# The conditioning projection of a two-layer transformer moved from full float32 products to weights split into two fp32r parts

## What was changed

Units of `w_ada` become ordinary split units. ScalarE writes `whi` and VectorE `wlo` for each of the 48, with three extra pairs of buffers for the first eight. The vector operand is split too: `silu4` holds two columns of rounded values and two of remainders. TensorE now multiplies this 4-column operand by `whi` and then `wlo` for each of the eight row blocks, 16 fp32r matmuls into 4 output rows, and turns the result with two transposes. ScalarE copies 8 instead of 4 columns, and VectorE adds the two halves (`mods4`) in `modulation`. Inside the attention the split for a later side job is put behind the ScalarE copy, and on VectorE ahead of `combine`. The numbering of the units is shifted, and a weight slot is released when its split is done and no longer when its job is.

```diff
...
-    loads = [("ada", win(w_ada[0], UW * a)) for a in range(8)]
+    loads = [("s", win(w_ada[0], UW * a)) for a in range(8)]
     loads += [("s", win(w_in_even[0], c0)) for c0 in EVEN_STARTS]
     for here in jobs:
-        loads += [("ada", win(w_ada[a // 24], UW * (a % 24))) for kind, a, _ in here if kind == "ada"]
+        loads += [("s", win(w_ada[a // 24], UW * (a % 24))) for kind, a, _ in here if kind == "ada"]
     loads += [("s", win(w_out_even[0], UW * u)) for u in range(4)]
...
+        whi += [place(f"first_whi{i}", [P, KT, UW], F32R, C + 16 * KB * i) for i in range(3)]
+        wlo += [place(f"first_wlo{i}", [P, KT, UW], F32R, C + 16 * KB * i + 8 * KB) for i in range(3)]
+
...
         gate = place("gate", [P, 2, D], F32)
+        mods4 = place("mods4", [P, 96, 4], F32, G)
         S2 = at[0]
...
         rt2 = place("rt2", [P, UW], F32, S2 + 11 * KB)
-        modrow = [place("modrow0", [P, UW], F32, S2 + 10 * KB), place("modrow1", [P, UW], F32, S2 + 11 * KB)]
+        modrow = [place("modrow0", [4, UW], F32, S2 + 10 * KB), place("modrow1", [4, UW], F32, S2 + 11 * KB)]
         krT = place("krT", [32, TOK], F32)
...
         silu = place("silu", [P, KT, 2], F32)
-        silu32 = place("silu32", [P, KT, 32], F32, G)
+        silu4 = place("silu4", [P, KT, 4], F32R)
         sexp = place("sexp", [P, 2 * KT], F32)
...
-        W_IN0, W_OUT0, W_FF0 = 0, 8, 12
+        W_IN0, W_ADA, W_OUT0, W_FF0 = 8, 16, 56, 60
         W_IN1 = W_FF0 + 32
...
         raw_of_unit = [r for r, l in enumerate(loads) if l[0] in ("s", "ff")]
-        raw_of_ada = [r for r, l in enumerate(loads) if l[0] == "ada"]
-        R_OUT0 = raw_of_unit[W_OUT0]
+        ada_unit = lambda a: a if a < 8 else W_ADA + a - 8
         bias_raw = [r for r, l in enumerate(loads) if l[0] == "bias"]
...
                     sp.wait_ge(s_mx, s_first_[1, 32 + 8 * bias_raw.index(r) + 7] + 1)
-                elif loads[r][0] == "ada":
-                    sp.wait_ge(s_job, job_index["ada", raw_of_ada.index(r), 0] + 1)
                 else:
...
                         slot_free(r - 2)
-                    if r == R_OUT0 + 2:
+                    if r == W_OUT0 + 2:
...
-        def raw_slot(r):
-
+        def wslot(w):
+
+            return (2, 3, 4, 1, 0, 2, 3, 1)[w] if w < 8 else w % 2
+
+        def unit_before(w):
+
+            if w < 10:
+                return {5: 0, 6: 1, 7: 3, 8: 4, 9: 7}.get(w)
+            return w - 2
+
+        def raw_slot(w):
+            r = raw_of_unit[w]
             return first_raw[r] if r < 6 else raw[r % 2]
...
                         for mt in range(2):
-                            last = pe.matmul(bank(7)[:, UW + 2 * mt:UW + 2 * mt + 2],
-                                             modrow[before % 2][:, P * mt:P * mt + P], group_sum,
-                                             start=True, stop=True)
+                            last = pe.transpose(bank(7)[:, UW + 4 * mt:UW + 4 * mt + 4],
+                                                modrow[before % 2][0:4, P * mt:P * mt + P], ident[0:4, 0:4])
                     if kind == "ada":
-                        r = raw_of_ada[a]
-                        wait_raw(pe, r)
+                        w = ada_unit(a)
+                        pe.wait_ge(s_lo, w + 1)
                         for k in range(KT):
-                            rows_ = slice(32 * (k % 4), 32 * (k % 4) + 32)
-                            last = pe.matmul(ps[rows_, 512 * 7:512 * 7 + UW], silu32[:, k, :], raw_slot(r)[:, k, :],
-                                             start=(k < 4), stop=(k >= 4))
+                            for part in (whi, wlo):
+                                last = pe.matmul(bank(7, UW, 4), silu4[:, k, :], part[wslot(w)][:, k, :],
+                                                 start=(k == 0 and part is whi), stop=(k == KT - 1 and part is wlo))
                 else:
...
-            if W_IN0 <= w < W_OUT0:
+            if w < W_IN0:
+                return s_job, w + 1
+            if W_ADA <= w < W_OUT0:
+                return s_job, job_index["ada", w - W_ADA + 8, 0] + 1
+            if W_IN0 <= w < W_ADA:
                 return s_g, G_IN0 + NT * (w - W_IN0 + 1)
...
                 r = raw_of_unit[w]
-                act.wait_ge(s_raw[r % 2], 16 * (r // 2 - 2) + dyn_raw)
-                if w >= 2:
-                    end, value = unit_end(w - 2)
+                if r < 6:
+                    act.wait_ge(s_first[r], 16)
+                else:
+                    act.wait_ge(s_raw[r % 2], 16 * (r // 2 - 2) + dyn_raw)
+                if unit_before(w) is not None:
+                    end, value = unit_end(unit_before(w))
                     act.wait_ge(end, value + dyn_end)
-                act.activation(whi[w % 2][:, :, :], raw[r % 2][:, :, :], ACT.Copy).then_inc(s_hi, 1)
+                act.activation(whi[wslot(w)][:, :, :], raw_slot(w)[:, :, :], ACT.Copy).then_inc(s_hi, 1)
...
                     if before is not None:
-                        ins = act.activation(mods[:, 2 * before:2 * before + 2, :].rearrange("p a b -> p (a b)"),
-                                             bank(7)[:, UW:UW + 4], ACT.Copy)
+                        ins = act.activation(mods4[:, 2 * before:2 * before + 2, :].rearrange("p a b -> p (a b)"),
+                                             bank(7)[:, UW:UW + 8], ACT.Copy)
                     if kind == "ada":
-                        ins = act.activation(modrow[a % 2][:, :], bank(7, UW), ACT.Copy)
+                        ins = act.activation(modrow[a % 2][:, :], bank(7, UW, 4), ACT.Copy)
                     ins.then_inc(s_jobf, 1)
...
                 for u in range(n_units):
-                    if u + 1 < n_units:
+                    if u + 1 < n_units or layer == 0:
                         split_hi(w0 + u + 1)
...
                             side_copy(job)
+                            if job[0] == "ada" and ada_unit(job[1]) + 2 <= W_OUT0:
+                                split_hi(ada_unit(job[1]) + 2)
...
                 pre_squares("pre00", b)
+            for w in range(3):
+                split_hi(w)
             for a in range(8):
                 side_copy(("ada", a, 0))
+                if a + 3 < W_IN0:
+                    split_hi(a + 3)
             side_copy(("flush", 7, 0))
...
                 side_copy(("head", 0, t))
+            split_hi(W_ADA + 1)
             attention(0)
-            split_hi(W_OUT0)
             for k, s in norm_list("out0"):
...
                 dve.wait_ge(s_hi, w + 1 + dyn)
-                r = raw_of_unit[w]
-                dve.tensor_tensor(wlo[w % 2][:, :, :], raw[r % 2][:, :, :], whi[w % 2][:, :, :].bitcast(F32),
+                dve.tensor_tensor(wlo[wslot(w)][:, :, :], raw_slot(w)[:, :, :], whi[wslot(w)][:, :, :].bitcast(F32),
                                   ALU.subtract).then_inc(s_lo, 1)
...
+                link(dve.tensor_tensor(mods[:, lo_:hi_, :], mods4[:, lo_:hi_, 0:2], mods4[:, lo_:hi_, 2:4], ALU.add))
                 link(dve.tensor_tensor(mods[:, lo_:hi_, :], mods[:, lo_:hi_, :],
...
                 for u in range(n_units):
-                    if u + 1 < n_units:
+                    if u + 1 < n_units or layer == 0:
                         split_lo(w0 + u + 1)
...
                         output(i - 2)
+                    if layer == 0 and i < n:
+                        for job in jobs[i]:
+                            if job[0] == "ada":
+                                split_lo(ada_unit(job[1]) + 1)
                     if i < n and steps[layer][i][0] == "diff":
...
             dve.wait_ge(s_silu, 2)
-            link(dve.memset(silu32[:, :, :], 0.0))
-            dve.tensor_copy(silu32[:, :, 0:2], silu[:, :, :]).then_inc(s_silu, 1)
+            link(dve.tensor_copy(silu4[:, :, 0:2], silu[:, :, :]))
+            dve.tensor_tensor(silu4[:, :, 2:4], silu[:, :, :], silu4[:, :, 0:2].bitcast(F32),
+                              ALU.subtract).then_inc(s_silu, 1)
             dve.wait_ge(s_ac, 2)
...
             link(dve.tensor_scalar(subc[:, :], colv[:, C_SUB:C_SUB + 1], 1.0 - LAM_INIT, None, ALU.mult))
+            for w in range(8):
+                split_lo(w)
             dve.wait_ge(s_jobf, 9)
...
             attention(0)
-            split_lo(W_OUT0)
...
```

More of the change, by code:

```diff
@@ L46 @@
 C_G, C_B, C_C, C_QG, C_KG, C_SUB, C_END = 0, 64, 160, 176, 178, 179, 180
-K_ID, K_ONE, K_SEL, K_END = 0, 128, 256, 258
+K_ID, K_ONE, K_END = 0, 128, 256
 T_CH, T_SH, T_CM, T_SM, T_END = 0, 32, 96, 112, 144
@@ L203, in build @@
         ones = kons[:, K_ONE:K_ONE + P]
-        group_sum = kons[:, K_SEL:K_SEL + 2]
         ps = stack.enter_context(nc.psum_tensor("ps", [P, 8 * 512], F32))
@@ L543, in ff @@
                 ff_load(layer, 2, 7, 1, r0 + 1, w0 + 29)
-            straight(6, 8)
+            straight(6, W_IN0)
             load_h([NT // 2 - 1])
-            straight(8, 10)
+            straight(W_IN0, W_IN0 + 2)
             sp.wait_ge(s_job, 8)
@@ L550, in _ @@
```

(6 more changed lines are left out.)

## The program it belongs to

```python
silu_c, silu_cc = jax.nn.silu(c), jax.nn.silu(c_ctx)
h, hc = x, ctx
for layer in range(DEPTH):            # DEPTH = 2, D_MODEL = 1024
    mod = jnp.split((silu_c @ w_ada[layer] + b_ada[layer])[:, None, :], 6, axis=-1)
    mod_c = jnp.split(silu_cc @ w_ada[layer] + b_ada[layer], 6, axis=-1)
    a_lat = modulate(rms_norm(h, g[0]), mod[0], mod[1])
    a_ctx = modulate(rms_norm(hc, g[0]), mod_c[0], mod_c[1])
    o_lat, o_ctx = even_mixer(...) if layer % 2 == 0 else odd_mixer(...)
    h = h + mod[2] * rms_norm(o_lat, g[1])
    f = channel_mixer(modulate(rms_norm(h, g[2]), mod[3], mod[4]), w_ff1[layer], w_ff2[layer])
    h = h + mod[5] * rms_norm(f, g[3])
    ...
```

## Where the time went without the edit

| what | value |
|---|---|
| time, median of 3 (lowest to highest) | 1968.67 us (1968.51 to 1970.45) |
| profiled execution: its own time, its span | 1968.67 us, 1966.9 us |
| busy share of the span: PE, DVE, ACT | 94%, 47%, 35% |
| the chain that ended last, by engine | PE 87%, DVE 4%, ACT 4% |
| 20 to 60 us, busy PE, DVE, ACT | 32.7, 8.8, 14.0 us of 40 |
| 300 to 335 us (MLA steps), busy PE, DVE, ACT | 35.0, 15.5, 15.6 us of 35 |
| 460 to 500 us (differential steps), busy PE, DVE, ACT | 40.0, 27.5, 22.2 us of 40 |
| 540 to 560 us (end of attention), busy PE, DVE, ACT | 16.2, 17.2, 7.4 us of 20 |

### One profiled run, no edit

How to read it: one execution, slowest core, us unless ns; L and a number is a source line. 1 busy time by engine, 2 the same in 40 slices (tenths; PEclk the granted TensorE clock), 3 DMA queues, 4 the chain that set the end, 5 groups by cost and what they waited for, 6 DMA issues and landing times.

```text
span 1966.9 us, 28684 instructions
## 1 busy us (share of the span) xinstructions
PE 1853.9 (94%) x11508; PEld 1578.4 (80%) x11508; DVE 921.5 (47%) x1545; ACT 690.8 (35%) x1280; POOL 87.1 (4%) x238
## 2 busy tenths in 40 slices
PE   5899999999998999999999995899999969999997
PEld 3899667677787888888888875899997968888885
DVE  0453244456654533334333346922667364444445
ACT  3432344445535422112211225332544353223221
POOL 4300000000003000000000022000000010000000
PEclk9999999999998999999999997999999989999999
DMA  9211022376431111121111111111101313322321
GB/s 316 68 53 56 1 86 91 101 227 216 139 129 42 66 65 50 62 82 55 52 64 64 63 43 44 48 61 27 61 23 44 108 44 107 98 95 88 104 90 59
DMA packets 132922, 161.86 MB, mean 82 GB/s; under 512 B 3024, under 2 KB 113488, under 8 KB 132304
## 3 DMA queue, kind: packets, MB, share of 16 engines
q1 hardware_dynamic: 132816, 160.37, 25.2%
HBM read 156.17 MB, written 2.10 MB: 80 GB/s over the span
## 4 chain that ended last, share of the span: by engine, by line
PE 87%; DVE 4%; ACT 4%; issue 2%; POOL 2%; DMA 1%; SPq 0%; DVEq 0%; ACTq 0%; POOLq 0%
PE ps L796 21%; PE ps L643 13%; PE ps L645 13%; PE ps L644 13%; PE ps L694 7%; PE ps L727 7%; PE ps L714 4%; PE ps L664 3%; PE ps L580 2%; PE ps L671 1%; PE ps L656 1%; ACT junk L1074 1%; PE ps L674 1%; ACT whi L1066 1%; DMA first_raw<-in_w_ada 1%
## 5 line engine op out<-in xcount | busy, mean ns | idle before, releaser
L643 PE MATMUL ps<-whi,uhi 128*128 128x512 f32 (+1 forms) x960 | 342.8, 357 | 4.3 <-DVE ulo L1487 3.2
L645 PE MATMUL ps<-whi,ulo 128*128 128x512 f32 (+1 forms) x960 | 340.3, 354 | 0.0
L644 PE MATMUL ps<-wlo,uhi 128*128 128x512 f32 (+1 forms) x960 | 340.2, 354 | 0.0
L1066 ACT ACTIVATE whi<-raw 128x2048 fp32r<-128x2048 f32 x89 | 169.8, 1908 | 296.3 <-PE ps L645 296.1
L1459 DVE TENSOR_TENSOR wlo<-raw,whi 128x2048 fp32r<-128x2048 f32 x89 | 204.0, 2292 | 119.8 <-ACT whi L1066 119.4
L643 PE MATMUL ps<-whi,ahi 128*128 128x256 f32 x752 | 218.8, 291 | 13.5 <-DVE wlo L1459 6.8
L796 PE MATMUL ps<-ahi,wlo 128*128 128x512 f32 x720 | 219.3, 359 | 0.0
L796 PE MATMUL ps<-ahi,whi 128*128 128x512 f32 x720 | 216.7, 355 | 0.7 <-ACT relu L1309 0.6
L796 PE MATMUL ps<-alo,whi 128*128 128x512 f32 x720 | 216.7, 355 | 0.0
L644 PE MATMUL ps<-wlo,ahi 128*128 128x256 f32 x752 | 215.5, 287 | 0.0
L645 PE MATMUL ps<-whi,alo 128*128 128x256 f32 x752 | 215.4, 286 | 0.0
(11 more groups left out here) (178 smaller groups left out, 2485.2 us busy)
## 6 DMA issues: line engine op xcount, KB each, us to landing
raw<-in_w_ff SPq DMA_DIRECT2D x64, 1024.0 KB, 5.1
raw<-in_w_ada SPq DMA_DIRECT2D x42, 1024.0 KB, 5.2
raw<-in_w_in_odd SPq DMA_DIRECT2D x9, 1024.0 KB, 5.2
raw<-in_w_in_even SPq DMA_DIRECT2D x8, 1024.0 KB, 5.4
first_raw<-in_w_ada SPq DMA_DIRECT2D x6, 1024.0 KB, 12.0
h<-in_x SPq DMA_DIRECT2D x4, 1024.0 KB, 7.2
raw<-in_w_out_even SPq DMA_DIRECT2D x4, 1024.0 KB, 4.9
raw<-in_na_bias SPq DMA_DIRECT2D x4, 1024.0 KB, 5.0
```

The costliest lines, as they stand in the source:

```text
L643: pe.matmul(dst, lhs[0], rhs[0], start=first, stop=False)
L644: pe.matmul(dst, lhs[0], rhs[1], start=False, stop=False)
L645: return pe.matmul(dst, lhs[1], rhs[0], start=False, stop=last)
L1066: act.activation(whi[w % 2][:, :, :], raw[r % 2][:, :, :], ACT.Copy).then_inc(s_hi, 1)
```

## Timing with the edit

Change in run time: +1.4%.

The kernel got slower: 1995.9 us (median of 3, 1995.35 to 1997.06) against 1968.67 us, a ratio of 1.0137 with a 95% interval of 1.0124 to 1.015. The profiled execution has a span of 1992.8 us against 1966.9 us.

The account below looks back on a forecast made before the run. The prediction took TensorE to bound the kernel where the side jobs run. Its terms, 24 + 10 + 5 - 2 = 37 us more, gave 2005 us as likeliest, with a range of 1985 to 2025 us.

Parts of the forecast that it names:

- The TensorE term: TensorE's side jobs in the attention: about 2.05 us each instead of 1.44, 0.6 us more in each of 40, 24 us.
- Ten us more for VectorE: Over the attention, above all short context steps: VectorE becomes a second limit, splits holding up the next transposes; 10 us more.
- Five us more before the first normalisation: Before the first normalisation: new matmuls, first job 4.2 us later, less waiting for selection; 5 us more, between none and 14.
- Two us less at the attention's end: End of the attention: one split leaves VectorE's busy path, 2 us less.
- The way to a faster kernel that was named: Narrow matmuls fill neighbours' gaps, splits hide in VectorE, TensorE's clock rises, selection and end split saved: about 1961 us; faster 0.05.

## Review

### Why the prediction was right in its direction and too high by a third

The forecast was 2005 us, 37 us slower; the change made the kernel 27 us slower (1995.9 against 1968.67 us), inside the range of 1985 to 2025 us.

**The main cause.** The loss is made in the first layer's attention, which went from 309.0 to 334.4 us. There TensorE sets the pace, busy for 332.6 of the 334.4 us, and its side job, which stands there 40 times, went from 1.44 to 2.04 us where it was read. With this job and almost no splits the attention took 332.9 us, with the old job and almost no splits 309.2 us: the job by itself makes 23.7 of the 25.4 us. It is a sufficient cause but not the only one. With the old job and all the splits the attention took 330.1 us, so the splits by themselves would make 20.9 us, in two ways. In the differential part, 9.8 us longer, VectorE became the full engine (124.6 of 130.3 us). In the MLA part, 11.1 us longer, VectorE worked for only 120.6 of 199.8 us, but its half of a split held the weight slot, so that loads landed later and TensorE stood idle for 7.6 us behind ScalarE. The job and the splits overlap, as they work on different engines at the same time: undoing either alone brings back only 1.5 us (the splits) or 4.3 us (the job) of the attention.

**The TensorE term: right.** The prediction put the longer job at 2.05 us and its cost at 24 us. Measured were 2.04 us a job and 23.7 us for the job alone. Two small misses cancel in the first of these: the products took 1.83 us and not 1.9, the transposes 0.21 us and not 0.15. The Trainium skill ("TensorE: Matmul & The Clock Gate", section "Back-to-back issue gap") gives N / 2.4 + 2.5 ns as the gap of an isolated matmul at 2.4 GHz, by which 256 columns would be an estimated 109 ns. The trace shows 114 ns from start to start at a granted clock of 1.00, close to it, in a row of matmuls that each have a weight load beside them.

**Ten us more for VectorE: wrong, and the step that failed.** The prediction saw VectorE and TensorE need almost the same time in the differential steps (46 and 45 us where there had been 40), and then put 10 us for VectorE on top of TensorE's 24. But the splits run beside the longer job and not after it. With the job in place they added 334.4 - 332.9 = 1.5 us. The hold-up that the term stood for, transposes that wait for a combination behind a split, is there with the old job, where TensorE's weight loads waited 5.0 us for it in all, and nearly gone with the new one, where they waited 0.3 us. The concern itself was real: with the old job VectorE was the full engine in the differential steps, and that kernel took 1993.39 us with both halves of the splits against 1973.63 us with ScalarE's half alone. What failed was the sum: two limits on two engines called for the larger, with a little for the joints. The way in which the splits cost in the MLA steps beside the old job, by late landings, was not foreseen.

**Five us more before the first normalisation: right in sign, too large.** The prediction weighed a slow rate of 0.21 us a matmul against a fast one of 0.12 us. The trace shows the first job at the slow rate and the later ones at the fast one, 1.9 us a job, and the stage now ends behind the landing of its last unit at 36.93 us. The attention starts 2.0 us later (230.7 against 228.7 us). In this stage the new job pays: with the old one behind the same splits the attention started at 235.0 us.

**Two us less at the attention's end: about right.** Before, both halves of a split stood between the attention and the first product behind it, which started 5.2 us after the first transposes of the attention's output; now it starts 2.1 us after them. From the attention's end to the end of the span passed 1427.7 us against 1429.2 us, 1.5 us less. The measured sum is 25.4 + 2.0 - 1.5 = 25.9 us, the difference of the two spans.

**Why the old job was short.** Eight float32 matmuls of 256 columns took 1.0 us although one such matmul of the scores takes 0.49 us (two in 0.97 us). In the trace of the kernel before, which counts a float32 matmul twice, the eight products, the two scores and the values behind them are:

```profile
473.58 1.07 PE L664 MATMUL ps<-raw,silu 128*32 128x256 f32 x16
474.58 1.13 PE L694 MATMUL ps<-dkT,dqz 128*128 128x256 f32 x4
475.55 1.50 PE L727 MATMUL ps<-dv,pT 128*128 128x128 f32 x12
```

In one group of 32 output rows the same eight took 3.57 us, and the kernel, with almost no splits in the attention, 2092.57 us against 1972.2 us. So the four groups ran at the same time, and 3.6 times faster. The Trainium skill ("TensorEngine Tiling (Array Packing)", section "Performance Considerations") gives four-fold column tiling for a stationary side of 32 columns; this case's trace agrees, with 1.0 us in four groups against 3.57 us in one. The fp32r job has cheaper matmuls, 0.114 us each, but 16 of them one behind the other in the same four output rows: 1.83 us against 1.0 us. That is the exchange the change makes.

**The way to a faster kernel that was named** had four conditions. All but the first job of the first stage did run at the faster rate, the splits did hide, and the selection and the split at the attention's end did go; but the narrow matmuls did not run into their neighbours' gaps, as they took 1.83 us where the old products took 1.0 us, and that one decided.

### What to carry to other kernels

Where a change loads two engines that work side by side, price each against the same step and take the larger; add the two only where one waits for the other. An engine that is not full can still cost time through what it releases, as VectorE's half of a split did here by holding a weight slot. Undoing one of two overlapping causes can give almost nothing back (here 1.5 or 4.3 of 25.4 us), so such a run can clear a guilty part, and only the run with both undone (here 1972.2 us) shows what they cost. Before trading matmuls for cheaper ones, see in the trace whether the old ones overlap: here eight took 1.0 us where one like them takes 0.49 us.

### What the runs showed of the hardware that was not expected

ScalarE's half of a split cost almost nothing by itself, although ScalarE takes the exponentials after it: with the old job and this half alone the kernel took 1973.63 us against 1972.2 us with neither half. It does cost when the load is late: with both halves ScalarE stood for 38.7 us in splits whose unit had not landed, against 7.5 us, and the kernel took 1993.39 us.

A matmul that fills 4 output rows is no cheaper than one that fills 128: the fp32r matmuls of the job started 0.114 us apart, and the chain of the kernel before gives fp32r matmuls of 256 columns into 128 rows 0.12 us each.
